# Triangular inverse of the RWKV-7 mixer: unmasked factor, predicated copies, and products 32 columns wide

## The chip, the cores and the metric

The kernel runs on one core of one Trainium2 chip. The metric is device time in microseconds (us): 1589.73 us is the median of three runs of the kernel before (1588.74 to 1590.25).

Engines are named as in the profile: PE (matrix products), PEld (PE's weight loads), DVE (vector), ACT (scalar), POOL (GpSimd) and SP (which only issues transfers here). PSUM is the memory that PE writes, SBUF the one that it reads.

## The reference, cut to what matters

One decoder layer: an input projection, a mixer (RWKV-7 and retention), an output projection, a mixture of experts and a gated embedding. Only the RWKV-7 half of the mixer is touched. Per head, the reference runs a scan over time:

```
def step(S, inp):
    r_t, w_t, k_t, v_t, kk_t, a_t = inp
    sa = einsum('bhvk,bhk->bhv', S, -kk_t)
    S = S * w_t + sa[..., None] * (kk_t * a_t) + v_t[..., None] * k_t
    return S, einsum('bhvk,bhk->bhv', S, r_t)
```

The kernel does it for 128 tokens at a time. Inside such a tile, what token t takes from the earlier tokens s is a strictly triangular 128x128 matrix L per head, and the scan becomes products with the inverse of (1 - L). The inverse is built by doubling: from inverses of diagonal blocks of size b to those of size 2b, in levels j = 0 to 6 with b = 2^j.

## The kernel before, in words

**Stages.** `project` (to about 345 us), `mixer` (345 to about 919 us), `merge`, `route`, `experts` and `finish`, one after the other with barriers between them. The change lies in `mixer`.

**The mixer's loop.** Eight prompt tiles of 128 tokens (t = 0 to 7), then one sample tile of 64 tokens. In the profile they begin at 353, 412, 473, 536, 597, 663, 723, 782 and 837 us. Each engine has its own program, `prologue`, `body(t)` and `epilogue`, and runs it strictly in the written order; semaphores (`Signal`) join them. So every instruction of an engine waits for all those written ahead of it.

**One prompt tile.** PE turns the inputs (`turn`), makes L (`lower`; ACT copies it to `L`, 128x256 for each of two groups g of four heads) and the gram matrices `G`. The two diagonal 64x64 blocks of each L lie on partitions 0 to 63 and 64 to 127. `M` holds the inverse so far and `MT` its transpose. Level 0 is a masked copy into `M` (L1398) and, on POOL, `MT` = L times mask (L1687) plus the unit matrix (L1689). Then, for j = 1 to 5 (`level` of each engine) and for each g:

- POOL multiplies L by the mask of the level and writes `ET` (L1678).
- PE forms X from ET and M (L880). ACT copies X to SBUF (L1158).
- PE forms the products of MT with X (L897, for `M`, not at the last level) and of X with MT (L901, for `MT`), each 8 products of 64x64 by 64x64; as each float32 product is two instructions, a group has 16.
- DVE adds the first product into the even blocks' columns of `M` (L1431) and the second into the odd blocks' columns of `MT` (L1434).

Level 6 joins the two halves.

**What lies between the levels.** DVE, in order: level 2, `chunk` 0, `f_mix` of the next tile (L1320), `chunk` 1, level 3, `f_lora` (L1325), `f_kk1` (L1329 to L1333), `gated_b` (L1509), `scaled_a` (L1513 to L1519), level 4, `f_z`, chunks 2 and 3, `gated_a`, level 5, and then more of the next tile's input and this tile's end. A `chunk` (ACT L195, DVE L200) splits a piece of the expert weights into two halves for a later stage; ACT issues its transfers (`swap`). POOL, in order: `first` (levels 0 and 1), level 2, `norms` of the tile before (L1711, L1713), levels 3 and 4, `scaled_b` (L1719 to L1723), `f_rn` (L1674), level 5, `diagonal` (L1700, L1701), `tail` (L1705, L1707).

**The sample tile** has only levels 1 and 2. DVE starts it with `ret_spread` (eight L1539), then L1398 and the grams; PE's products with the stored state (`sample_in`, L1008 and L1016) stand ahead of level 1 and wait for the grams.

Of the kernel before, what the change touches and what calls it, by code (L numbers as in the profile page):

```python
# [99 lines left out]
EARLY_CHUNKS = CHUNKS - TILE_CHUNKS * (NT - 1)  # L100
C_READY, V2_READY, O_READY = 2, 16, 25


def shape_constants():
# [28 lines left out]
    for kind in range(2):  # L133
        ok = np.ones((P, P), bool) if kind == 0 else (s // DS == t // DS) & (s < TS) & (t < TS)
        for q in range(3):
            mc[kind, :, MC_GRAM + q * P:MC_GRAM + (q + 1) * P] = ok & ((s < t) if q == 1 else (s <= t))
        for h in range(HB):
            dec = np.where(s <= t, np.exp(lg[h] * np.maximum(t - s, 0)), 0.0) * NK ** -0.5
            at = MC_D + (h % 2 * 2 + h // 2) * P
            mc[kind, :, at:at + P] = dec * ok  # L140
        def compact(x):
            return np.concatenate([x[:HALF, :HALF], x[HALF:, HALF:]], 0)

        for j in range(LEVELS - 1):
            b = 1 << j
            up = ok & (s // (2 * b) == t // (2 * b)) & (s // b % 2 == 0) & (t // b % 2 == 1)
            mc[kind, :, MC_LVL + j * HALF:MC_LVL + (j + 1) * HALF] = compact(up)
            if j == 0:
                mc[kind, :, MC_M0:MC_M0 + HALF] = compact(up.T)
# [287 lines left out]
class Arena:  # L437
# [3 lines left out]
    PARTS = (("sh", SHIFT_W), ("curB", IN_W - SHIFT_W), ("fc", FC_N), ("bt", WA), ("kt", WA), ("gate", WA), ("kh", HB * NK),  # L441
             ("wlo", WA), ("wga", WA), ("mc", MC_N), ("mtu", HA * HALF))

# [41 lines left out]
def mixer(nc, const, arena, proj, fconst, s0T_d, r0_d, yT_d, wkv_p, ret_p, wkv_s, ret_s, w_out, wo_in, wx, ws, sorted_h):  # L485

    signals = []
    with ExitStack() as ctx:
# [50 lines left out]
        scT = sb("scT", [P, HB, P])  # L539
        ET_all, M_all, MT_all, X_all = (sb(n, [P, HA, HALF]) for n in ("ET", "M", "MT", "X"))  # L540
        L, ET, M, MT, X = ([z[:, 4 * g:4 * g + 4] for g in range(2)] for z in (L_all, ET_all, M_all, MT_all, X_all))
        MTu = [z.rearrange("p (h t) -> p h t", h=HA) for z in (sb("mtu", [P, HA * HALF]), arena.part["mtu"])]
# [144 lines left out]
        def _(sp):  # L687
# [61 lines left out]
        def _(pe):  # L749
# [108 lines left out]
            def scores(t):  # L858
# [241 lines left out]
        def _(act):  # L1100
# [212 lines left out]
        def _(dve):  # L1313
# [77 lines left out]
            def lowers(t, c):  # L1391
# [277 lines left out]
        def _(pool):  # L1669
# [5 lines left out]

            def mask_e(t, g, j, c):
                m = c[:, MC_LVL + j * HALF:MC_LVL + (j + 1) * HALF].unsqueeze(1).broadcast_to([P, 4, HALF])
                tt(ET[g][:], L[g][:], m, ALU.mult).then_inc(et_g.sem, 1)  # L1678

            def first(t, c):  # L1680

                m0 = c[:, MC_LVL:MC_LVL + HALF].unsqueeze(1).broadcast_to([P, 4, HALF])
                for g in range(2):
                    pool.wait_ge(l_a.sem, l_a.at(t, g + 1))
                    mask_e(t, g, 1, c)
                for g in range(2):
                    tt(MT[g][:], L[g][:], m0, ALU.mult).then_inc(mt0_g.sem, 1)  # L1687
                    pool.wait_ge(mt0_g.sem, mt0_g.at(t, 2 * g + 1))
                    tt(MT[g][:], MT[g][:], eye_c.unsqueeze(1).broadcast_to([P, 4, HALF]), ALU.add).then_inc(mt0_g.sem, 1)  # L1689

            def level(t, j, c):
                for g in range(2):
                    pool.wait_ge(x_p.sem, x_p.at(t, 2 * (j - 2) + g + 1))
                    mask_e(t, g, j, c)

# [29 lines left out]
            def start():  # L1725
                nc.gpsimd.memset(halves[:], -0.5).then_inc(half_set.sem, 1)
                nc.gpsimd.memset(one[:], 1.0).then_inc(half_set.sem, 1)
                nc.gpsimd.memset(zero[:], 0.0).then_inc(half_set.sem, 1)
                pool.wait_ge(half_set.sem, 3)
                const.wait(pool)  # L1730
                f_rn(0)

            def body(t, u, i):
                first(t, mc)
                level(t, 2, mc)
                if later(t, 1):
                    norms(t - 1)
                level(t, 3, mc)
                level(t, 4, mc)
                if later(t, 1):  # L1740
                    scaled_b(t - 1)
                f_rn(t + 1)
                level(t, 5, mc)
                diagonal(t)
                tail(t, u)

            def end():
                first(NT, mcs)
                level(NT, 2, mcs)
                norms(NT - 1)  # L1750
# [1095 lines left out]
```

## Time and profile before

| | us |
|---|---|
| median of 3 runs | 1589.73 |
| profiled execution, its own time | 1575.79 |
| its span, first to last instruction | 1574.1 |
| PE busy | 1306.7 (83%) |
| DVE busy | 920.8 (58%) |
| ACT busy | 468.6 (30%) |
| POOL busy | 395.7 (25%) |
| POOL L1678, `ET`, 80 of them | 83.7 |

The shares are means over stages. Slices of the span (39 us each) show PE at 90% or more in the first eight, in the projection, and between 60% and 80% in the mixer, where DVE lies between 60% and 80% too. The profile's chain of what ended last covers only the last stages, so the mixer has to be read by its own stretches.

### The profile page before, as it was taken

Reading aid. Unit: us, or ns where it says so; the run is one execution under the profiler, and the core shown is the slowest. Engines: PE = TensorE matmul, PEld = TensorE weight load, DVE = VectorE, ACT = ScalarE, POOL = GpSimd, SP = SyncE. Lnnn points to the kernel's source line nnn. Section 1 sums busy time; section 2 is a strip of 40 time slices with the busy share of each in tenths; the row PEclk is TensorE's granted clock in tenths of the full one; section 3 lists DMA queues with packets and bytes.
Section 4 is the critical chain, followed back from the end, with each engine's and each line's share of the span. In section 5 each row is a group of like instructions: output and inputs, shape, how many; then the busy total and the mean of one; then the engine's idle time right before and its main releaser. Section 6 shows DMA issues by size and latency. Waiting matters only on the chain. (4 is left out here: it accounts for less than half of the span.)

```text
span 1574.1 us, 31690 instructions
## 1 busy us (share of the span) xinstructions
PE 1306.7 (83%) x12154; PEld 822.3 (52%) x12155; DVE 920.8 (58%) x1534; ACT 468.6 (30%) x801; POOL 395.7 (25%) x455
## 2 busy tenths in 40 slices
PE   6999999947788786877878949981699999976987
PEld 3555566626666675666667525440355555533443
DVE  5466545447787786786876854443143333436785
ACT  3233334323333333333422122220132322322232
POOL 0022222203435245254352101114100000012331
PEclk9999999969888988898997669995799999998999
DMA  9899999989533434425220433318889887333431
GB/s 388 308 368 373 374 332 321 332 300 384 184 113 137 167 109 166 167 77 188 93 79 15 152 134 121 112 68 349 337 329 345 339 347 289 120 131 123 143 128 54
DMA packets 108940, 338.17 MB, mean 215 GB/s; under 512 B 9745, under 2 KB 43153, under 8 KB 106393
## 3 DMA queue, kind: packets, MB, share of 16 engines
q1 hardware_dynamic: 63000, 168.42, 28.6%
q0 software_dynamic: 31136, 114.57, 20.3%
q10 hardware_dynamic: 14688, 53.48, 9.5%
q8 instruction: 92, 1.51, 0.4%
q14 instruction: 24, 0.19, 0.0%
HBM read 203.53 MB, written 132.94 MB: 214 GB/s over the span
## 5 line engine op out<-in xcount | busy, mean ns | idle before, releaser
L317 PE MATMUL pj_ps<-pj_wh,pj_xh 128*128 128x448 f16 (+1 forms) x576 | 196.2, 341 | 14.3 <-DVE pj_wl L200 14.3
L317 PE MATMUL pj_ps<-pj_wl,pj_xh 128*128 128x448 f16 (+1 forms) x576 | 196.1, 341 | 0.0
L317 PE MATMUL pj_ps<-pj_wh,pj_xl 128*128 128x448 f16 (+1 forms) x576 | 196.1, 340 | 0.0
L2291 PE MATMUL ex_ps<-ex_w,ex_xh 128*128 x512 | 153.5, 382 | 3.3 <-issue 1.7
L200 DVE SCALAR_TENSOR_TENSOR pj_xT<-pj_xT 128x1024 f16<-128x1024 f32 x61 | 74.7, 1225 | 77.6 <-ACT pj_xT L195 77.4
L1678 POOL TENSOR_TENSOR mx_ET<-mx_L,arena 128x256 f32<-128x256 f32 x80 | 83.7, 1067 | 120.7 <-ACT mx_L L1148 110.3
L195 ACT ACTIVATE pj_xT<-pj_xT 128x1024 f16<-128x1024 f32 x61 | 64.3, 1054 | 136.0 <-DMA pj_xT<-in_wx 113.3
L2291 PE MATMUL ex_ps<-ex_w,ex_xl 128*128 x256 | 97.5, 381 | 0.0
L2397 DVE SCALAR_TENSOR_TENSOR ex_th<-ex_th,ex_ps 128x256 f32<-128x256 f32 x32 | 13.5, 421 | 131.3 <-ACT ex_th L2355 131.3
L897 PE MATMUL mx_ps<-mx_X,mx_MT 64*64 64x64 f32 x1312 | 67.5, 250 | 25.2 <-ACT mx_X L1158 22.7
L2597 PE MATMUL fi_gate<-h_rows,fi_hh 128*128 128x512 f16 x288 | 87.1, 385 | 1.4 <-DVE fi_hl L200 1.4
L317 PEld LDWEIGHTS pj_ps<-pj_wh,pj_xh 128*128 128x128 f16 x576 | 56.5, 98 | 59.1 <-issue 14.6
L880 PE MATMUL mx_ps<-mx_M,mx_ET 64*64 64x64 f32 x1344 | 56.9, 236 | 36.5 <-POOL mx_ET L1678 26.2
L2291 PEld LDWEIGHTS ex_ps<-ex_w,ex_xh 128*128 128x128 f16 x512 | 50.3, 98 | 58.1 <-issue 5.3
L317 PEld LDWEIGHTS pj_ps<-pj_wh,pj_xl 128*128 128x128 f16 x576 | 56.6, 98 | 45.5 <-issue 0.9
L317 PEld LDWEIGHTS pj_ps<-pj_wl,pj_xh 128*128 128x128 f16 x576 | 56.5, 98 | 45.3 <-issue 0.7
L880 PEld LDWEIGHTS mx_ps<-mx_M,mx_ET 64*64 64x64 f32 x1344 | 50.2, 148 | 52.4 <-issue 51.1
L334 POOL DMA_DIRECT2D pj_xT<-in_wx x61 | 32.5, 533 | 178.6 <-DMA ws<-pj_xT 151.9
L2307 PE MATMUL ex_ps<-arena,ex_hidh 128*128 x256 | 76.1, 379 | 1.2 <-DVE ex_hidl L200 1.2
L897 PEld LDWEIGHTS mx_ps<-mx_X,mx_MT 64*64 64x64 f32 x1312 | 58.0, 162 | 34.6 <-issue 34.5
L424 DVE SCALAR_TENSOR_TENSOR arena<-pj_ps,pj_mus 128x448 f32<-128x448 f32 x72 | 41.5, 620 | 57.1 <-PE pj_ps L317 57.1
L1897 PE MATMUL mg_ps<-mg_woh,mg_yh 128*128 128x512 f16 x144 | 56.0, 389 | 15.2 <-DVE mg_yl L200 15.2
(447 smaller groups left out, 2901.6 us busy)
## 6 DMA issues: line engine op xcount, KB each, us to landing
ex_w<-ws SPq DMA_DIRECT2D x16, 2048.0 KB, 10.0
pj_xT<-in_wx POOLq DMA_DIRECT2D x61, 512.0 KB, 6.2
ws<-pj_xT POOLq DMA_DIRECT2D x61, 512.0 KB, 6.8
mx_s0T<-in_wx ACTq DMA_DIRECT2D x35, 512.0 KB, 5.1
ws<-mx_r ACTq DMA_DIRECT2D x35, 512.0 KB, 3.4
sorted_h<-mx_zero SPq DMA_DIRECT2D x32, 512.0 KB, 8.7
arena<-ws SPq DMA_DIRECT2D x16, 1024.0 KB, 13.7
ex_x<-sorted_h POOLq DMA_DIRECT2D x32, 512.0 KB, 8.2
```

Source lines behind the costliest of these rows:

```text
L195: return act.activation(hi, x, ACT.Copy, scale=scale)
L200: return dve.scalar_tensor_tensor(lo, x, scale, hi, ALU.mult, ALU.subtract)
L317: mm = nc.tensor.matmul(bank[b][:, 0:width], x[:, m, k], packed(y, u, mixed)[:, k], start=(k == 0 and n == 0), stop=(k == KD - 1 and n == 2))
L334: pool.dma_start(raw[c % ring], wx[c]).then_inc(raw_in[c % ring], 16)
L424: nc.vector.scalar_tensor_tensor(stage[b][:, k], bank[b][:, 0:SLICE_M], 1.0 / W_SCALE, mus[:, k, s * SLICE_M:(s + 1) * SLICE_M], ALU.mult, ...
L880: m = mm(B[2 + g][c, h * HALF:(h + 1) * HALF], ET[g][c, h], M[g][c, h], start=True, stop=True)
L897: m = mm(B[4 + g][c, h * HALF:(h + 1) * HALF], MT[g][c, h], X[g][c, h], start=True, stop=True)
L1678: tt(ET[g][:], L[g][:], m, ALU.mult).then_inc(et_g.sem, 1)
L1897: m = nc.tensor.matmul(B[2 * u + half][:], x[u][:, k], w[:, k, 512 * half:512 * half + 512], start=(k == 0 and n == 0), stop=(k == KD - 1 ...
L2291: m = mm(B[u][:], a[u][:, k], w, start=(k == 0 and n == 0), stop=(k == KD - 1 and n == 2))
L2307: m = mm(B[5 + half][:], a[u][:, f], w, start=(f == 0 and n == 0), stop=(f == NF - 1 and n == 2))
L2597: m = nc.tensor.matmul(bank[:], x[:, k], w[:, k, cols], start=(k == 0 and n == 0), stop=(k == blocks - 1 and n == 2))
```

## The change

L is no longer masked: the products take the whole L, and what lies outside the blocks of a level is kept out by a predicated copy at the end of the chain, which writes only the elements that a mask selects. `ET`, its signals and POOL's `first`, `mask_e` and `level` are gone.

- PE, all levels: the moving operand is only the even blocks' columns of `M` or `X`, or the odd ones' of `MT`: 32 columns instead of 64. The weights stay 64x64, and the number of products stays.
- ACT: X's copy is 128x128 instead of 128x256, into the even columns of `X`, which POOL sets to zero once at the start.
- DVE: the additions L1431 and L1434 become predicated copies (each behind a `nop` that carries its wait). After L1398, two more predicated copies (128x256) write L's level 0 into `MT`.
- POOL: `eye`, one copy of the unit matrix into `MT` (128x512), for the next tile, behind `tail`; `norms`, `scaled_b` and `f_rn` move up.
- The masks shrink (five masks of 64 columns become two of 32, with one column for each pair of blocks); two small parts keep the arena's size.

```
+        eye_g = sig("eye_g", 1)                  # in place of mt0_g and et_g
...
 PE level:
-                    pe.wait_ge(et_g.sem, et_g.at(t, n + g + 1))
                     if j == 1:
+                        pe.wait_ge(l_a.sem, l_a.at(t, g + 1))
...
-  m = mm(B[2 + g][c, h * HALF:(h + 1) * HALF], ET[g][c, h], M[g][c, h], start=True, stop=True)
+  m = mm(B[2 + g][c, h * side:(h + 1) * side], L[g][c, h], even(M[g][c, h], j), start=True, stop=True)
...
-  m = mm(B[4 + g][c, h * HALF:(h + 1) * HALF], MT[g][c, h], X[g][c, h], start=True, stop=True)
+  m = mm(B[4 + g][c, h * side:(h + 1) * side], MT[g][c, h], even(X[g][c, h], j), start=True, stop=True)
...
-  m = mm(B[6 + g][c, h * HALF:(h + 1) * HALF], X[g][c, h], MT[g][c, h], start=True, stop=True)
+  m = mm(B[6 + g][c, h * side:(h + 1) * side], X[g][c, h], odd(MT[g][c, h], j), start=True, stop=True)
 ACT level:
-  cp(X[g][:], B[2 + g][:, 0:4 * HALF].rearrange(...)).then_inc(x_a.sem, 1)
+  even = X[g].rearrange("p h (n two b) -> p h n two b", two=2, b=1 << j)[:, :, :, 0]
+  cp(even, B[2 + g][:, 0:2 * HALF].rearrange("p (h n b) -> p h n b", h=4, b=1 << j)).then_inc(x_a.sem, 1)
 DVE lowers, behind the two copies into M:
+                dve.wait_ge(eye_g.sem, eye_g.at(t))
+                for g in range(2):
+                    dve.wait_ge(l_a.sem, l_a.at(t, g + 1))
+                    dve.nop(nofuse=True)
+                    nc.vector.copy_predicated(MT[g][:], up, L[g][:]).then_inc(m0_d.sem, 1)
 DVE level:
-  tt(x, half(B[4 + g][:, 0:4 * HALF], 0), x, ALU.add).then_inc(m_d.sem, 1)
+  dve.nop(nofuse=True)
+  nc.vector.copy_predicated(half(M[g], 0), own(MC_MM), product(B[4 + g], 0)).then_inc(m_d.sem, 1)
...
-  tt(x, half(B[6 + g][:, 0:4 * HALF], 1), x, ALU.add).then_inc(mt_d.sem, 1)
+  dve.nop(nofuse=True)
+  nc.vector.copy_predicated(half(MT[g], 1), own(MC_MT), product(B[6 + g], 1)).then_inc(mt_d.sem, 1)
 POOL:
+            def eye(t):
+                if later(t, 1):
+                    pool.wait_ge(mt_p.sem, mt_p.at(t - 1))
+                pool.nop(nofuse=True)
+                nc.gpsimd.tensor_copy(MT_all[:], eye_c.unsqueeze(1).broadcast_to([P, HA, HALF])).then_inc(eye_g.sem, 1)
...
             def body(t, u, i):
-                first(t, mc)
-                level(t, 2, mc)
                 if later(t, 1):
                     norms(t - 1)
-                level(t, 3, mc)
-                level(t, 4, mc)
-                if later(t, 1):
                     scaled_b(t - 1)
                 f_rn(t + 1)
-                level(t, 5, mc)
                 diagonal(t)
                 tail(t, u)
+                eye(t + 1)
```

## Rows read from the trace of the kernel before

**Rows 1.** Busy time by stretch, tile t = 2; columns: engines, PE clock, DMA share, GB/s
```profile
472.70:535.30 62.60, 49.50 (x888) 41.48 (x886) 49.38 (x90) 22.72 (x47) 26.26 (x24) 0.85 0.41 147
```

**Rows 2.** Waits, all prompt tiles (345 to 837 us); us in total, times, longest
```profile
PE mx_ps L880 <- POOL mx_ET L1678: 26.2, 12, 4.4
...
DVE mx_M L1431 <- PE mx_ps L897: 20.5, 24, 2.7
...
DVE mx_MT L1434 <- PE mx_ps L901: 13.0, 26, 2.7
```

**Rows 3.** Timeline of DVE, tile t = 2, levels 3 and 4; start, duration, [idle before]
```profile
487.94 2.59 DVE L1320 TENSOR_TENSOR arena<-arena,mx_past 128x1792 f32<-128x1792 f32 x1
...
493.27 0.29 DVE L1431 TENSOR_TENSOR mx_M<-mx_ps,mx_M 128x128 f32<-128x128 f32 x1 [1.07 <-PE mx_ps L897]
...
495.83 0.29 DVE L1434 TENSOR_TENSOR mx_MT<-mx_ps,mx_MT 128x128 f32<-128x128 f32 x1 [0.56 <-PE mx_ps L901]
496.04 1.21 DVE L1325 TENSOR_SCALAR arena<-arena 128x128 f32<-128x128 f32 x1
...
501.42 0.69 DVE L1517 TENSOR_TENSOR mx_y<-mx_y,mx_vec 128x512 f32<-128x512 f32 x1
502.15 1.10 DVE L1519 TENSOR_TENSOR mx_y<-mx_y,mx_t 128x512 f32<-128x512 f32 x1
503.17 0.28 DVE L1431 TENSOR_TENSOR mx_M<-mx_ps,mx_M 128x128 f32<-128x128 f32 x1
503.37 0.28 DVE L1434 TENSOR_TENSOR mx_MT<-mx_ps,mx_MT 128x128 f32<-128x128 f32 x1
```

**Rows 4.** Timeline of POOL and PE, tile t = 2, level 3
```profile
487.93 5.54 POOL L1678 TENSOR_TENSOR mx_ET<-mx_L,arena 128x256 f32<-128x256 f32 x4
...
488.80 0.89 PE L880 MATMUL mx_ps<-mx_M,mx_ET 64*64 64x64 f32 x16 [2.58 <-POOL mx_ET L1678]
...
495.90 1.26 POOL L1723 TENSOR_TENSOR mx_y<-mx_y,mx_vec 128x512 f32<-128x512 f32 x1
```

**Rows 5.** Timeline of DVE and PE: t = 4 around level 3, t = 7 level 2
```profile
617.58 0.29 DVE L1431 TENSOR_TENSOR mx_M<-mx_ps,mx_M 128x128 f32<-128x128 f32 x1 [2.73 <-PE mx_ps L897]
...
619.82 0.22 DVE L1325 TENSOR_SCALAR arena<-arena 128x128 f32<-128x128 f32 x1
...
797.43 0.21 PE L901 MATMUL mx_ps<-mx_MT,mx_X 64*64 64x64 f32 x1 [2.88 <-issue]
```

**Rows 6.** Timeline of DVE: last wait of level 5 in t = 7
```profile
815.94 0.29 DVE L1434 TENSOR_TENSOR mx_MT<-mx_ps,mx_MT 128x128 f32<-128x128 f32 x1 [0.56 <-PE mx_ps L901]
```

**Rows 7.** Timeline of PE's weight loads: level 3 of t = 2, and the sample tile
```profile
493.74 1.00 PEld L897 LDWEIGHTS mx_ps<-mx_X,mx_MT 64*64 64x64 f32 x16
494.60 1.00 PEld L901 LDWEIGHTS mx_ps<-mx_MT,mx_X 64*64 64x64 f32 x16
...
847.61 6.91 PEld L1016 LDWEIGHTS mx_ps<-mx_arT,mx_s0T 64*64 64x64 f32 x128 [4.10 <-DVE mx_G L1403]
```

**Rows 8.** Busy time of these two stretches, with PE's clock
```profile
492.10:496.00 3.90, 3.90 (x80) 3.90 (x78) 1.15 (x5) 0.73 (x3) 3.74 (x5) 0.51 0.89 289
...
847.60:854.60 7.00, 6.99 (x128) 6.91 (x128) 0.00 (x0) 0.00 (x0) 0.00 (x0) 0.50 0.01 2
```

**Rows 9.** Timeline of DVE in the sample tile: `ret_spread`, L1398, a tiny operation
```profile
836.97 2.94 DVE L1539 TENSOR_TENSOR mx_past<-mx_curB,mx_mcs 64x512 f32<-64x512 f32 x3
...
844.37 0.67 DVE L1539 TENSOR_TENSOR mx_e<-mx_curB,mx_mcs 64x512 f32<-64x512 f32 x1
844.97 0.76 DVE L1398 COPY_PREDICATED mx_M<-mx_mcs,mx_ps 128x256 f32<-128x256 uint32 x2
...
868.29 0.17 DVE L1456 TENSOR_SCALAR mx_var<-mx_var 128x4 f32<-128x4 f32 x1
```

**Rows 10.** Timeline, tile t = 2: DVE's first gram, and POOL's copy in `diagonal`
```profile
476.35 1.95 DVE L1403 TENSOR_TENSOR mx_G<-mx_ps,arena 128x384 f32<-128x384 f32 x4 [2.42 <-PE mx_ps L856]
...
509.04 0.67 POOL L1700 COPY arena<-mx_MT 128x512 f32<-128x512 f32 x1 [5.20 <-DVE mx_MT L1434]
```

More of the change, by code:

```diff
@@ L80 @@
 MC_LVL = MC_M0 + HALF
-MC_EYE = MC_LVL + (LEVELS - 1) * HALF
+MC_MM = MC_LVL + HALF
+MC_MT = MC_MM + HALF // 2
+MC_EYE = MC_MT + HALF // 2
 MC_CDEC = MC_EYE + HALF
@@ L101, with pair_at @@
 C_READY, V2_READY, O_READY = 2, 16, 25
+def pair_at(j):
+    return HALF // 2 - HALF // (1 << j)
 def shape_constants():
@@ L142, in compact @@
             return np.concatenate([x[:HALF, :HALF], x[HALF:, HALF:]], 0)
-        for j in range(LEVELS - 1):
+        up = ok & (s // 2 == t // 2) & (s % 2 == 0) & (t % 2 == 1)
+        mc[kind, :, MC_LVL:MC_LVL + HALF] = compact(up)
+        mc[kind, :, MC_M0:MC_M0 + HALF] = compact(up.T)
+        valid = (np.arange(P) < (P if kind == 0 else TS))[:, None]
+        row = np.arange(P)[:, None] % HALF
+        for j in range(1, LEVELS - 1):
             b = 1 << j
[L146 to L149, printed above, removed]
+            pairs = HALF // (2 * b)
+            own = valid & (row // (2 * b) == np.arange(pairs)[None, :])
+            mc[kind, :, MC_MM + pair_at(j):MC_MM + pair_at(j) + pairs] = own & (row // b % 2 == 1)
+            mc[kind, :, MC_MT + pair_at(j):MC_MT + pair_at(j) + pairs] = own & (row // b % 2 == 0)
         mc[kind, :, MC_EYE:MC_EYE + HALF] = compact(s == t)
@@ L441 @@
     PARTS = (("sh", SHIFT_W), ("curB", IN_W - SHIFT_W), ("fc", FC_N), ("bt", WA), ("kt", WA), ("gate", WA), ("kh", HB * NK),
-             ("wlo", WA), ("wga", WA), ("mc", MC_N), ("mtu", HA * HALF))
+             ("wlo", WA), ("wga", WA), ("mc", MC_N), ("mtu", HA * HALF), ("rest", HALF + P // 8))
     def __init__(self, nc, ctx):
@@ L539, in mixer @@
         scT = sb("scT", [P, HB, P])
-        ET_all, M_all, MT_all, X_all = (sb(n, [P, HA, HALF]) for n in ("ET", "M", "MT", "X"))
-        L, ET, M, MT, X = ([z[:, 4 * g:4 * g + 4] for g in range(2)] for z in (L_all, ET_all, M_all, MT_all, X_all))
+        M_all, MT_all, X_all = (sb(n, [P, HA, HALF]) for n in ("M", "MT", "X"))
+        L, M, MT, X = ([z[:, 4 * g:4 * g + 4] for g in range(2)] for z in (L_all, M_all, MT_all, X_all))
         MTu = [z.rearrange("p (h t) -> p h t", h=HA) for z in (sb("mtu", [P, HA * HALF]), arena.part["mtu"])]
@@ L560, in mixer @@
         rv_spread = [past[0:TS, 512 * n:512 * n + 512] for n in range(3)] + [z[0:TS] for z in (kk, kp, t3, ga, e3)]
-        u_spread = [z[0:TS].rearrange("p a t -> p (a t)") for z in (X_all, ET_all, M_all)] + [z[0:TS] for z in (e1, e2)] + [spread[:, n] for n in range(3)]
+        u_spread = [z[0:TS].rearrange("p a t -> p (a t)") for z in (X_all, L_all, M_all)] + [z[0:TS] for z in (e1, e2)] + [spread[:, n] for n in range(3)]
         s0T = sb("s0T", [P, DB, 4, NA])
@@ L597, in mixer @@
         s0_d = sig("s0_d", 2)
-        m0_d = sig("m0_d", 2)
+        m0_d = sig("m0_d", 4)
         m_d = sig("m_d", 2 * MASKED)
@@ L713, in _ @@
             load(1, 1, 0)
-            sp.wait_ge(half_set.sem, 3)
+            sp.wait_ge(half_set.sem, 4)
             for j in range(SLOTS // P):
@@ L865, in scores, with even, odd @@
                 m.then_inc(sc_p.sem, 1)
+            def even(x, j):
+                return x.rearrange("p (n two b) -> p n two b", two=2, b=1 << j)[:, :, 0]
+            def odd(x, j):
+                return x.rearrange("p (n two b) -> p n two b", two=2, b=1 << j)[:, :, 1]
             def level(t, j, last=LEVELS - 1, between=None):
-                n = 2 * (j - 1)
+                n, side = 2 * (j - 1), HALF // 2
+                if j == 1:
+                    pe.wait_ge(half_set.sem, 4)
                 for g in range(2):
-                    pe.wait_ge(et_g.sem, et_g.at(t, n + g + 1))
                     if j == 1:
+                        pe.wait_ge(l_a.sem, l_a.at(t, g + 1))
                         pe.wait_ge(m0_d.sem, m0_d.at(t, g + 1))
@@ L889, in level @@
                     if j == 1:
-                        pe.wait_ge(mt0_g.sem, mt0_g.at(t, 2 * g + 2))
+                        pe.wait_ge(m0_d.sem, m0_d.at(t, 2 + g + 1))
                     else:
@@ L1150, in level @@
             def level(t, j, between=None):
+                if j == 1:
+                    act.wait_ge(half_set.sem, 4)
                 for g in range(2):
@@ L1398, in lowers @@
                     nc.vector.copy_predicated(M[g][:], m0, B[6 + g][:, 0:4 * HALF].rearrange("p (h t) -> p h t", t=HALF)).then_inc(m0_d.sem, 1)
+                up = c[:, MC_LVL:MC_LVL + HALF].bitcast(U32).unsqueeze(1).broadcast_to([P, 4, HALF])
+                dve.wait_ge(eye_g.sem, eye_g.at(t))
[3 more added lines that the diff above has]
+                    nc.vector.copy_predicated(MT[g][:], up, L[g][:]).then_inc(m0_d.sem, 1)
             def grams(t, q, c):
@@ L1420, in level, with product, own @@
             def level(t, j, c, last=LEVELS - 1):
+                b, pairs = 1 << j, HALF >> (j + 1)
                 def half(x, side):
-                    return x.rearrange("p (n two b) -> p n two b", two=2, b=1 << j)[:, :, side]
+                    return x.rearrange("p h (n two b) -> p h n two b", two=2, b=b)[:, :, :, side]
+                def product(bank, side):
+                    return bank[:, 0:2 * HALF].rearrange("p (h n b) -> p h n b", h=4, b=b)
+                def own(at):
+                    at += pair_at(j)
+                    return c[:, at:at + pairs].bitcast(U32).unsqueeze(1).unsqueeze(3).broadcast_to([P, 4, pairs, b])
                 for g in range(2):
@@ L1674, in f_rn @@
                 tt(rn[:], ss[:], halves[:, 0:HA], ALU.pow).then_inc(rn_g.sem, 1)
[L1676 to L1694, printed above, removed]
+            def eye(t):
[3 more added lines that the diff above has]
+                nc.gpsimd.tensor_copy(MT_all[:], eye_c.unsqueeze(1).broadcast_to([P, HA, HALF])).then_inc(eye_g.sem, 1)
             def diagonal(t):
@@ L1728, in start @@
                 nc.gpsimd.memset(zero[:], 0.0).then_inc(half_set.sem, 1)
-                pool.wait_ge(half_set.sem, 3)
+                nc.gpsimd.memset(X_all[:], 0.0).then_inc(half_set.sem, 1)
+                pool.wait_ge(half_set.sem, 4)
                 const.wait(pool)
+                eye(0)
                 f_rn(0)
             def body(t, u, i):
-                first(t, mc)
-                level(t, 2, mc)
                 if later(t, 1):
                     norms(t - 1)
-                level(t, 3, mc)
-                level(t, 4, mc)
-                if later(t, 1):
                     scaled_b(t - 1)
                 f_rn(t + 1)
-                level(t, 5, mc)
                 diagonal(t)
                 tail(t, u)
+                eye(t + 1)
             def end():
-                first(NT, mcs)
-                level(NT, 2, mcs)
                 norms(NT - 1)
```

5 lines of the change are left out of this document (removed).

## The prediction

> **What bounds the kernel now.** The profile's own chain ends in the last stages and says nothing of the mixer, so I read the mixer by stretches, then its waits, then DVE's timeline through one tile. In the stretch of tile t = 2 the reader is to see DVE busy 49.4 us of 62.6, as busy as PE, and POOL at only 26.3 [rows 1]. DVE is the thinner cover: from its scores at 482.8 us to the end of the tile it runs without a hole except at the levels of the inverse. The waits say how large those holes are: over the eight prompt tiles DVE waits 20.5 us for the product of `M` and 13.0 us for that of `MT`, 33.5 us together, and PE waits 26.2 us for POOL's `ET` [rows 2]. The timeline joins the two. In t = 2 POOL's four masks for levels 3 and 4 take 5.54 us, and X's product waits 2.58 us for the first of them [rows 4]; at the end of that chain DVE comes back from `f_mix` and a chunk, and finds level 3's products late by 1.07, 0.56, 0.56 and 0.57 us (the first and the last of the four stand in [rows 3]).
>
> By level and tile (gaps in DVE's timeline) the 33.5 us are these:
> - Level 3, t = 1 to 6, 24 waits: 2.76, 2.76, 2.47, 3.89, 2.13 and 3.83, together 17.8 us (first and last of t = 2 in [rows 3], the longest of t = 4 in [rows 5]).
> - Level 5, 16 waits in t = 0 and 3 to 7: 10.3 us (the last of them, 0.56, in [rows 6]).
> - t = 0, levels 2 and 4: 2.4 us.
> - t = 7, level 2: 3.0 us, of which 2.71 is a stall of PE's own issue, behind no engine [rows 5].
>
> Everything that DVE does later in the tile, and the next tile's start, which waits for DVE's last chunk, follows that time, and the mixer ends in a barrier. So a microsecond off DVE's line is a microsecond off the kernel.
>
> **The change part by part.**
>
> *POOL's masks go.* Then X's product of level 3 waits only for `M` of level 2. In t = 2 that is ready at 486.4 us, the first product of X would be copied at about 487, and the second copy, which stands behind ACT's `swap`, at about 489.5; even at half clock (0.86 us for a group of 16, below) all four product groups are done by 491.5. DVE arrives from its second chunk at 492.2. So level 3's wait goes whole: **-17.8 us**, and 0.3 for t = 7.
>
> *Collisions of POOL and DVE.* Where both work on SBUF, one stands still: L1519 takes 1.10 us under a mask where its like takes 0.69, seven times (t = 1 to 7) [rows 3]: -2.9. `scaled_b` (L1719 to L1723) now hits the operations behind level 3: L1325 takes 1.21 us beside L1723, and 0.22 where it is alone [rows 3 to 5]; six such in all come to 5.1 us. Without the masks `scaled_b` starts some 5 us earlier, under `f_mix` and the chunk, where the masks are now (`f_mix` 2.59 [rows 3], against 2.02 where it came first); there it takes the masks' place at their price, so the 5.1 go, and only t = 7, where the masks missed `f_mix`, pays 0.6. In t = 0, which has no `scaled_b`, 1.1 go. `eye` is new: it runs at about 520 us in t = 2, when DVE works on two SBUF operands. Its form is that of L1700, 0.67 us [rows 10]; I take 0.41, a collision's price from L1519, eight times: +3.3. Net **-5.2 us** (-2.9 - 5.1 + 0.6 - 1.1 + 3.3).
>
> For `eye` the Trainium skill has a rule, SBUF — State Buffer, "Who interferes with whom": a DVE instruction with two SBUF inputs and a GpSimd one that reads SBUF lock each other out for the whole instruction. By it `eye` could cost its full 0.67, 5.4 us in all, and the sum would be 2.1 us smaller.
>
> *Additions become predicated copies, each with a `nop`.* The addition is 0.28 us long, and the next starts 0.20 behind it [rows 3]. A predicated copy of twice the elements takes 0.76 for two, so 0.38 at most [rows 9]: per element no dearer. The `nop` has one witness: L1398 stands behind two met waits and a `nop`, and starts 0.60 us after an L1539 began that is 0.67 long [rows 9]; the `nop` costs nothing there. From above: an instruction that does almost nothing lasts 0.17 [rows 9], and a broken overlap loses 0.08 (0.28 less 0.20), 0.25 together. I take 0, the only row with a `nop`.
>
> *Two more copies at the tile's start.* At most 0.38 each behind L1398. DVE then waits 2.42 us for the grams [rows 10], so they are hidden in every prompt tile (the shortest such gap is 1.7). They wait for L's copies, done at 472.9, and for `eye`, 15 us earlier. Without that cover they would cost 0.8 a tile, 6 us.
>
> *Half the columns on PE.* The trace has no product of 64x64 weights with 32 columns. At half clock a group of 16 instructions with 64 columns takes 0.86 us, 53 ns each [rows 7, 8]. The nearest row with fewer columns is L1016: the same weights, 16 columns, 128 instructions in 6.9 us, 54 ns each, at the same clock [rows 7, 8]. So the weight loads pace them, and I take no gain. The other end is half the time, 0.43 us a group. What stays with no gain is level 5's 10.3 us and the 2.4 us of t = 0, where PE alone is late. ACT's narrower copies of X (0.37 us now) lie beside.
>
> *POOL's order.* `norms` and `scaled_b` now stand first and wait for DVE's `norms1`, as before; `eye` stands behind `tail`, and nothing is queued behind it until the next tile's `norms`.
>
> *Sample tile.* Its eight L1539 take 8.0 us (836.97 to 844.97) because POOL builds `ET` and `MT` beside them; the last, alone, steps 0.60 [rows 9]. Eight at 0.60 are 4.8: -3.2. The two new copies stand ahead of the grams with nothing to hide them: +0.7 (L1398's pair steps 0.66). L1016 waits for those grams, 4.10 us [rows 7]: **-2.5 us**. PE's pause ahead of L1016 shrinks from 4.0 to 1.5 us. L1016 now runs at 1.2 GHz from end to end [rows 8], after that pause; before it PE was at 2.4. If the clock holds, 3.5 of 7.0 us go, and something of level 1 behind it. From 0 to 4, I take **-2.5**.
>
> *Start, constants, arena.* POOL's zeroing of X and the first `eye` run before the first L; the smaller masks are loaded during the projection. Nothing.
>
> **Sum.** -17.8 - 0.3 - 5.2 - 2.5 - 2.5 = -28.3 us. The profiled execution took 1575.79 us, 13.9 less than the median of the runs, so 1547.5 on its own scale; on that of the runs 1589.73 - 28.3 = **1561.4 us**.
>
> **The rivals.**
> - *PE gets faster too.* If a 32-column product takes half, level 5's wait and that of t = 0 shrink by up to 10.3 + 2.4 us, say 10: 1551 us. For it: those gaps follow PE's pace exactly, 0.56 us each [rows 6]. Against it: L1016. The Trainium skill, TensorE: Matmul & The Clock Gate, "Back-to-back issue gap", has the gap as N/1.2 ns on the cold clock, N the columns; by that alone the products would halve, and L1016's 16 columns at 54 ns disagree.
> - *Another wait takes the place of POOL's.* X's second copy stands behind ACT's store and fetch of a chunk, and PE may still be at half clock. If level 3 stays as late as now, only 5.2 + 2.5 are won: 1582 us. For it: PE is at 1.2 GHz through level 3 now [rows 8]. Against: by the times above PE is done 0.7 us before DVE comes (491.5 against 492.2).
> - *The copies cost more than the additions: slower.* There are 16 copies with a `nop` a tile on DVE's line behind level 1, 128, and some six in the sample tile. At 0.25 us each that is 33 us against 28.3: 1594 us. It decides from 0.21 us each. For it: the new forms have masks with a repeated inner element and runs of two elements at level 1's pairs. Against: L1398, whose mask is repeated over heads, and the `nop` ahead of it.
> - *Nothing.* If about half of that price is paid and level 3 keeps part of its wait, the two cancel: within 3 us.
>
> **How the numbers follow.** Forecast as above, 18 to 40 us faster: 0.60. PE faster too: 0.13. Another wait: 0.14. Slower by the copies: 0.08. Nothing: 0.05. A difference of 0.2%, 3.2 us, is what a measurement of this kernel can tell. Faster: 0.60 + 0.13 + 0.14 = 0.87; same 0.05; slower 0.08. The range of the likeliest alone is 1550 to 1572. The range of 8 in 10 takes in PE's halving below, with L1016 at full clock beside it, 1546, and the wait that returns above, 1584; the copies' full price lies outside.
>
> **What would show it.** Right: DVE's level 3 without waits in t = 1 to 6; L1325 at about 0.2 us and L1519 at 0.69; L1539 at 0.60 apart; product groups still 0.86 us at half clock; copies 0.20 apart. Wrong: copies 0.3 us apart or more; level 3 products still behind DVE's chunk, released by ACT's X; groups of 0.43 us.

## The result, and the profile after

The changed kernel takes **1624.07 us** (1622.95 to 1624.69, 4 runs), the kernel before 1589.24 us beside it: a ratio of 1.0234, 95% interval 1.0189 to 1.028. Forecast were 1561.4 us, from 1546 to 1584: the change loses 34.8 us where 28.3 were to be won. The profiled run of after took 1624.25 us, span 1622.6. Two runs of experiment 2 that took over 1.5% longer than the fastest of their kernel count as slow and stand outside its median and ratio.

DVE did what was forecast, PE did not. The page of after: engine, busy us (share of the span) and instructions; then the clock granted to PE, in tenths, in 40 slices, and the same row of before.

```profile
PE 1402.9 (86%) x12154; PEld 889.5 (55%) x12155; DVE 919.3 (57%) x1552; ACT 461.3 (28%) x801; POOL 302.7 (19%) x345
...
PEclk9999999965876857668577559995699999997999
...
PEclk9999999969888988898997669995799999998999
```

PE has the same number of instructions as before and half the columns in its most frequent ones, and is busy 96 us longer (1306.7 before); DVE's time is the same to 2 us; POOL is rid of 93 us. In the eight prompt tiles (slices 10 to 21 of either row) PE's clock was 8 and 9 tenths before, and now is 5 to 8.

DVE's timeline of t = 2, the answer to [rows 3] (start, duration, [idle before and what ended it]):

```profile
497.17 2.87 DVE L1341 TENSOR_TENSOR arena<-arena,mx_past 128x1792 f32<-128x1792 f32 x1
...
502.17 0.28 DVE L1467 COPY_PREDICATED mx_M<-arena,mx_ps 128x128 f32<-128x128 uint32 x1
502.37 0.28 DVE L1470 COPY_PREDICATED mx_MT<-arena,mx_ps 128x128 f32<-128x128 uint32 x1
...
502.96 0.50 DVE L1346 TENSOR_SCALAR arena<-arena 128x128 f32<-128x128 f32 x1
...
515.85 0.30 DVE L1467 COPY_PREDICATED mx_M<-arena,mx_ps 128x128 f32<-128x128 uint32 x1 [0.56 <-PE mx_ps L915]
516.71 0.30 DVE L1470 COPY_PREDICATED mx_MT<-arena,mx_ps 128x128 f32<-128x128 uint32 x1 [0.55 <-PE mx_ps L919]
...
524.44 0.68 DVE L1475 COPY arena<-mx_ps 64x512 f32<-64x512 f32 x1 [2.86 <-PE mx_ps L940]
```

Level 3 has no wait left, the copies stand 0.20 us apart, nop and mask included, and by the end of level 4 DVE is 4.1 us ahead of before (26.75 us after the tile's first copy, against 30.8). Then two copies of level 5 wait, and the copy behind level 6 waits 2.86 us for PE, which before it hardly did. Over the prompt tiles, DVE's waits (us in total, times, longest):

```profile
DVE mx_mean L1481 <- PE mx_ps L1071: 24.6, 7, 4.0
DVE arena L1475 <- PE mx_ps L940: 22.8, 8, 2.9
...
DVE mx_M L1467 <- PE mx_ps L915: 13.4, 17, 2.7
...
DVE mx_MT L1470 <- PE mx_ps L919: 9.6, 20, 0.6
```

The first two, 47 us, are new (0.4 us before). So the time went to PE, from level 5 to the chunk. Why PE is late there stands in the windows of t = 2 (stretch; busy us and instructions of PE, its weight loads, DVE, ACT, POOL; then PE's granted clock, DMA share, GB/s):

```profile
491.00:495.00 4.00, 3.94 (x120) 3.71 (x117) 3.72 (x10) 1.92 (x5) 0.47 (x1) 1.00 0.02 4
495.00:499.00 4.00, 3.67 (x81) 3.39 (x78) 3.97 (x8) 1.68 (x4) 3.92 (x4) 0.71 0.19 76
499.00:503.00 4.00, 2.23 (x43) 2.12 (x42) 4.00 (x7) 0.46 (x2) 3.92 (x2) 0.50 0.56 190
...
511.00:515.00 4.00, 3.57 (x69) 3.46 (x68) 4.00 (x7) 1.55 (x4) 0.00 (x0) 0.50 0.01 4
...
519.00:523.00 4.00, 4.00 (x22) 2.38 (x21) 2.50 (x4) 1.34 (x3) 0.00 (x0) 0.50 0.00 0
...
527.00:531.00 4.00, 4.00 (x17) 3.64 (x16) 3.93 (x9) 0.86 (x3) 0.34 (x1) 0.52 0.51 154
531.00:535.00 4.00, 3.90 (x65) 3.18 (x65) 2.05 (x2) 0.94 (x2) 2.98 (x3) 1.00 0.73 246
```

The kernel before, the same part of t = 2:

```profile
491.00:495.00 4.00, 3.74 (x70) 3.77 (x72) 1.81 (x4) 0.73 (x3) 3.92 (x5) 0.50 0.98 351
495.00:499.00 4.00, 2.34 (x53) 2.02 (x50) 2.74 (x5) 1.12 (x4) 2.08 (x2) 0.88 0.49 156
499.00:503.00 4.00, 4.00 (x68) 3.57 (x68) 3.86 (x7) 2.22 (x4) 3.49 (x3) 0.57 0.01 4
503.00:507.00 4.00, 2.39 (x59) 1.76 (x57) 4.00 (x9) 1.76 (x4) 0.83 (x1) 1.00 0.00 0
```

The clock falls to 1.2 GHz (0.50) between 496 and 497 us and stays there until about 531 us, through levels 3 to 6, the decay sums and the first products of the chunk. Before, in this part of the tile, it was down twice, from about 489 to 496 us and from about 499 to 503 us. Mind what PE did ahead of the fall: 120 instructions in 4 us, 3.94 us counted as busy; 96 of the 120 were 32-column products. Behind them came one pause of 0.29 us and level 3's first product, in which the clock fell. PE's timeline shows that the narrow products are no faster than the wide ones at either clock (groups of 16):

```profile
493.81 0.63 PE L919 MATMUL mx_ps<-mx_MT,mx_X 64*64 64x32 f32 x16
494.28 0.64 PE L915 MATMUL mx_ps<-mx_X,mx_MT 64*64 64x32 f32 x16
...
498.01 1.10 PE L919 MATMUL mx_ps<-mx_MT,mx_X 64*64 64x32 f32 x16
498.86 1.10 PE L915 MATMUL mx_ps<-mx_X,mx_MT 64*64 64x32 f32 x16
...
522.43 1.97 PE L940 MATMUL mx_ps<-mx_MT,mx_X 64*64 64x64 f32 x16
```

One group follows the other by 0.47 us at the full clock (493.81 to 494.28) and by 0.85 at half (498.01 to 498.86), as the 0.86 of 64 columns at half clock [rows 7]; 64 columns at the full clock take 0.47 too (experiment 7). Half the columns in the same time: PE streams half as much, and looks as busy.

### The profile page after: what moved, and what is told of

Read it like the earlier page. It is cut to its first block and busy times, and to the rows that moved or that the text cites. A ratio compares the mean times of both kernels' runs of the same rounds, so it can differ in the third digit from the quotient of the medians.

```text
span 1622.6 us, 31728 instructions
## 1 busy us (share of the span) xinstructions
PE 1402.9 (86%) x12154; PEld 889.5 (55%) x12155; DVE 919.3 (57%) x1552; ACT 461.3 (28%) x801; POOL 302.7 (19%) x345
## 5 line engine op out<-in xcount | busy, mean ns | idle before, releaser
L915 PE MATMUL mx_ps<-mx_X,mx_MT 64*64 64x32 f32 x1312 | 73.4, 259 | 12.2 <-ACT mx_X L1179 9.3
L898 PE MATMUL mx_ps<-mx_M,mx_L 64*64 64x32 f32 x1344 | 65.8, 253 | 16.8 <-DVE mx_M L1467 10.5
L898 PEld LDWEIGHTS mx_ps<-mx_M,mx_L 64*64 64x64 f32 x1344 | 60.1, 174 | 36.1 <-issue 34.9
L915 PEld LDWEIGHTS mx_ps<-mx_X,mx_MT 64*64 64x64 f32 x1312 | 65.1, 181 | 23.1 <-issue 23.1
L919 PE MATMUL mx_ps<-mx_MT,mx_X 64*64 64x32 f32 x1344 | 74.9, 260 | 0.0
L2291 PE MATMUL ex_ps<-ident,ex_x 128*128 128x128 f32 x256 | 34.1, 277 | 40.1 <-DMA ex_x<-sorted_h 40.1
```

Source lines behind the costliest of these rows:

```text
L898: m = mm(B[2 + g][c, h * side:(h + 1) * side], L[g][c, h], even(M[g][c, h], j), start=True, stop=True)
L915: m = mm(B[4 + g][c, h * side:(h + 1) * side], MT[g][c, h], even(X[g][c, h], j), start=True, stop=True)
L919: m = mm(B[6 + g][c, h * side:(h + 1) * side], X[g][c, h], odd(MT[g][c, h], j), start=True, stop=True)
L2291: m = nc.tensor.transpose(B[2 + half][:, q * P:(q + 1) * P], x[w][:, k * P:(k + 1) * P], ident[:])
```

## The experiments

**Theory A.** The 32-column products stream too little, so the chip grants PE 1.2 GHz; PE, which had time to spare beside DVE, has none at that clock. **Rival B:** the predicated or strided copies cost the time. **Rival C:** the clock falls because POOL's waits are gone and PE's work is bunched otherwise. **Rival D:** the stride of what PE reads, or the place of the results, does it.

Each ratio below is against the kernel before on the same chip (medians of 1582 to 1584 us there).

**1. The width alone put back** (`wide`).

```diff
-mm(B[2+g][c, h*side:(h+1)*side], L[g][c, h], even(M[g][c, h], j), ...)
+mm(B[2+g][c, h*HALF:(h+1)*HALF], L[g][c, h], M[g][c, h], ...)
 # the products of M and MT likewise; ACT and DVE read the even or odd columns of the wide result
```

> The changed kernel with its three products 64 columns wide again; the copies of ACT and DVE still take only the even or odd blocks' columns, so their elements, the predicated copies, the free POOL and the instruction counts stay. Theory A (32-column products do half the work at the same pace, 0.85 us for 16 at half clock, so that the chip lets PE's clock fall to 1.2 GHz behind level 2 and keeps it there through level 6): the granted clock in the mixer comes back from 0.7 to 0.85 or more, the waits of DVE for levels 3, 6 and the output go, and the time comes to what was forecast for the rest of the change, 1555 to 1570 us. Rival C (the clock falls because POOL's masks are gone and PE's work comes in denser bursts with other pauses): clock stays near 0.7, 1615 to 1630 us. Rival B (the predicated copies and strided copies are the cost): no change, about 1624 us.

Measured: **1559.06 us** (1557.48 to 1562.16, 5 runs), ratio 0.9847 (0.9825 to 0.9869), 24.7 us faster than before. Same copies, same POOL, same instruction counts: B and C are out. Its windows, t = 1 and t = 2 whole, and three stretches of t = 2:

```profile
411.95:470.98 59.03, 48.65 (x879) 40.50 (x879) 50.51 (x93) 21.98 (x46) 16.78 (x11) 0.88 0.42 148
470.98:529.96 58.98, 48.67 (x879) 40.35 (x879) 50.32 (x92) 21.95 (x46) 16.42 (x11) 0.88 0.42 152
...
487.00:491.00 4.00, 1.30 (x38) 1.06 (x33) 4.00 (x4) 0.70 (x3) 3.92 (x2) 0.87 0.70 241
491.00:495.00 4.00, 3.88 (x60) 3.47 (x62) 3.27 (x9) 2.21 (x5) 1.65 (x2) 0.50 0.79 269
495.00:499.00 4.00, 4.00 (x76) 3.17 (x74) 3.90 (x10) 1.13 (x3) 1.29 (x1) 0.77 0.01 2
```

Here too the clock falls, but behind a pause (PE 1.30 us busy of 4), and level 4's wide products bring it back within 6 us. The same two tiles of the changed kernel:

```profile
418.05:483.01 64.96, 57.38 (x879) 46.25 (x879) 49.30 (x93) 22.02 (x47) 16.23 (x11) 0.74 0.39 141
483.01:552.98 69.97, 59.72 (x879) 48.72 (x879) 49.18 (x93) 22.07 (x46) 15.88 (x11) 0.70 0.42 152
```

The eight prompt tiles take 472.5 us in `wide`, 530.2 in the changed kernel, 491.5 before.

**2. The width alone changed in the kernel before** (`before_narrow`), in two of the three products; POOL's masks and DVE's additions stay.

```diff
-mm(B[4+g][c, h*HALF:(h+1)*HALF], MT[g][c, h], X[g][c, h], ...)
+mm(B[4+g][c, h*side:(h+1)*side], MT[g][c, h], even(X[g][c, h], j), ...)
-mm(B[6+g][c, h*HALF:(h+1)*HALF], X[g][c, h], MT[g][c, h], ...)
+mm(B[6+g][c, h*side:(h+1)*side], X[g][c, h], odd(MT[g][c, h], j), ...)
 # X's product stays 64 wide; DVE's additions read the 32 columns in one piece
```

> The kernel before, with POOL's masks and the additions on DVE kept, but the products of M and MT only 32 columns wide (X's odd columns are zero there, so they are left out of M's product, and MT's even ones are not needed); X's product stays 64 wide. Theory A: two thirds of the columns are gone that the change leaves out, so the clock falls in the mixer from 0.88 to 0.75 or less and the kernel takes 1600 to 1640 us, slower than before by 10 to 50 us. Rivals B and C: the columns are not the cause, no change within 5 us of the kernel before, clock 0.85 to 0.9.

Measured: **1622.66 us** (median of 4 runs, 1605.62 to 1623.53; two more took 1632.67 and 1639.8), ratio 1.0214 (1.0167 to 1.0261). Within the intervals this alone loses as much as the whole change. Its tiles t = 1 and t = 4:

```profile
412.76:474.83 62.07, 51.84 (x879) 43.13 (x879) 49.54 (x90) 22.72 (x46) 26.27 (x25) 0.80 0.40 141
...
606.47:681.39 74.92, 60.80 (x879) 49.63 (x879) 47.87 (x91) 22.70 (x46) 26.42 (x25) 0.68 0.39 143
```

The same 879 instructions of PE stand in a tile of 62 us and in one of 75, at a granted clock of 0.80 and of 0.68.

**3. One of the three products wide** (`x_wide`: the first edit of experiment 1 without the other two).

> The changed kernel with only the product X (the first of the three of each level) 64 columns wide; the products of M and MT stay 32 wide. Theory A with a cost that goes with the columns left out: a third of the way, about 1600 us, clock about 0.75. Theory A with a switch: either still 1620 us (clock 0.7) or all of it back (1565 us, clock 0.87), in some tiles the one and in some the other. Rivals B and C: no change, 1615 to 1630 us.

Measured: **1603.57 us** (1593.45 to 1616.12, 6 runs), ratio 1.0131 (1.009 to 1.0172). The median is a quarter (by the ratios) to a third (in us) of the way from the changed kernel to `wide`, but not because every tile is: t = 1 and t = 2 of one run are

```profile
412.44:471.85 59.41, 49.26 (x879) 40.60 (x879) 50.52 (x92) 21.96 (x46) 16.81 (x11) 0.87 0.41 145
471.85:542.35 70.50, 58.56 (x879) 47.29 (x879) 49.19 (x93) 22.06 (x46) 15.87 (x11) 0.72 0.42 156
```

Three tiles of the eight are as fast as in `wide` (59 us), the other five take 62 to 71: a tile keeps the clock or loses it for a good part. That is the switch; it would also explain the wide spread of the runs, which is not shown.

**4 and 5. Width by level** (`wide12`: levels 1 and 2 wide; `wide345`: levels 3 to 5 wide).

```diff
+wide = j <= 2            # wide345: j >= 3
+side = HALF if wide else HALF // 2
 # at the wide levels ACT and DVE read the wide results as in experiment 1
```

> The changed kernel with the products of levels 1 and 2 alone 64 columns wide, those of levels 3 to 5 are 32 wide. The clock falls at the end of level 2 in the changed kernel (t = 2, 496 us). Theory A, if what PE did in levels 1 and 2 brings the fall: clock 0.85, 1570 us. Theory A, if the narrow products behind the fall keep the clock down: clock about 0.7, 1605 to 1625 us. Rivals B and C: 1615 to 1630 us.

> The changed kernel with the products of levels 3 to 5 alone 64 columns wide, those of levels 1 and 2 are 32 wide: the other half of wide12 (1621 us). If the narrow products behind the fall keep the clock down and those of levels 1 and 2 do no harm: as wide, 1556 to 1568 us. If the narrow products of levels 1 and 2 bring the fall and the wide ones bring the clock back within a level, as they did in wide (0.52 at 493 to 497 us, 1.00 behind it): 1565 to 1590 us. If both halves are needed: above 1600 us.

Measured: `wide12` **1620.73 us** (1614.54 to 1622.53, 6 runs), ratio 1.0229 (1.0205 to 1.0254), and `wide345` **1569.22 us** (1565.86 to 1577.4, 6 runs), ratio 0.9922 (0.9891 to 0.9953). By the ratios the narrow products of levels 3 to 5 cost some 60 us over `wide`, those of levels 1 and 2 some 12. In levels 3 to 5 PE pauses for DVE, and the clock dips there in `wide` too (0.50 in its windows above); the wide products lift it again, and the narrow ones don't. Windows of t = 2, first `wide345`, then `wide12`:

```profile
480.00:484.00 4.00, 3.94 (x120) 3.71 (x118) 3.72 (x11) 1.31 (x5) 0.00 (x0) 1.00 0.02 4
484.00:488.00 4.00, 3.40 (x98) 2.96 (x94) 3.97 (x9) 2.02 (x3) 3.78 (x4) 1.00 0.05 17
...
496.00:500.00 4.00, 4.00 (x48) 2.61 (x44) 3.35 (x8) 1.06 (x1) 1.38 (x1) 0.50 0.03 9
500.00:504.00 4.00, 2.95 (x82) 2.61 (x82) 3.66 (x5) 1.55 (x4) 0.00 (x0) 0.92 0.02 4
```

```profile
499.00:503.00 4.00, 1.92 (x32) 1.81 (x32) 4.00 (x4) 0.62 (x3) 3.92 (x2) 0.70 0.65 234
...
527.00:531.00 4.00, 4.00 (x16) 3.64 (x16) 3.97 (x9) 1.28 (x3) 0.00 (x0) 0.50 0.40 132
```

The first row is the stretch that stood ahead of the fall in the changed kernel, with the same 96 narrow products. Here the clock holds behind it, and level 3 is wide. So in this tile the narrow products of levels 1 and 2 alone don't bring the fall.

**6. Same stride, 64 columns** (`wide_strided`).

```diff
-mm(B[2+g][c, h*HALF:(h+1)*HALF], L[g][c, h], M[g][c, h], ...)
+mm(B[2+g][c, h*HALF:(h+1)*HALF], L[g][c, h], M[g][c, h].rearrange("p (n two b) -> p two n b", ...), ...)
 # the products of M and MT likewise; ACT and DVE take their 32 columns in one piece
```

> The kernel with 64-column products again (the run called wide, 1559 us), but each product reads its 64 columns in the order even blocks, then odd blocks, so that PE reads with the stride that the 32-column products have and DVE and ACT take 32 columns in one piece. Theory A (the number of columns decides): 1555 to 1565 us, clock in the mixer 0.85 or more. Rival D (it was the stride in what PE reads, or the place in PSUM, and not the number of columns): 1600 to 1625 us, clock about 0.7.

Measured: **1557.39 us** (1553.74 to 1563.98, 4 runs), ratio 0.9837 (0.9805 to 0.9869). The stride is out. The place of the results in PSUM is not: in every run it went with the width, pieces of 32 columns for narrow products and of 64 for wide ones.

**7. Columns from elsewhere, beside the wide products** (`wide_hold`).

```diff
 level(t, 3)
+for _ in range(4):
+    mm(B[2][:, 4*HALF:8*HALF], ident[:], mcs[:, 0:4*HALF], start=True, stop=True)   # nothing reads it
 level(t, 4, between=...)
```

> The run called wide, with four more products of 128x128 weights and 256 columns, whose result nothing reads, put on PE between levels 3 and 4, where PE waits up to 2.6 us for DVE and the clock falls (t = 2: 0.62 and 0.52 between 489 and 497 us). Theory A's other side (what PE streams decides the clock, whatever it is): the clock through level 4 stays at 1.00 in most tiles, level 4's groups of 16 take 0.5 to 0.6 us instead of 0.9. The time moves little, since DVE finds level 4 done in most tiles anyway: 1553 to 1562 us. Rival (the filler only adds to PE's line): clock as in wide, 1560 to 1572 us.

Measured: **1558.47 us** (1552.77 to 1564.45, 6 runs), ratio 0.9857 (0.9827 to 0.9888): no different from `wide` in time, as expected, but the clock answers. Windows of t = 2 around level 4, and two of its product groups:

```profile
486.00:490.00 4.00, 3.07 (x40) 2.48 (x40) 4.00 (x2) 0.72 (x3) 3.84 (x3) 1.00 0.74 266
490.00:494.00 4.00, 2.56 (x68) 2.27 (x70) 3.27 (x10) 1.93 (x5) 1.65 (x2) 1.00 0.68 226
494.00:498.00 4.00, 2.76 (x62) 1.89 (x60) 3.90 (x10) 1.31 (x2) 1.75 (x1) 1.00 0.11 42
```

```profile
493.48 0.66 PE L919 MATMUL mx_ps<-mx_MT,mx_X 64*64 64x64 f32 x16
493.95 0.66 PE L915 MATMUL mx_ps<-mx_X,mx_MT 64*64 64x64 f32 x16
```

1.00 throughout where `wide` had 0.50 to 0.87. Over the whole kernel the mean granted clock is 0.911 to 0.925 in its six runs, and 0.901 to 0.909 in the five of `wide`. PE is *less* busy in these 12 us (8.39 us and 170 instructions, the added ones among them, against 9.19 us and 174 in `wide`), since they ran at the full clock. And the group of 64 columns takes 0.47 us there, the same as that of 32.

**8. Columns from elsewhere, beside the narrow products** (`narrow_fill`: the changed kernel with three such products behind level 2 and four behind level 3).

> The changed kernel with its 32-column products as they are, and seven products of 128x128 weights and 256 columns without a reader on PE: three between levels 2 and 3, four between levels 3 and 4, about 3 us of PE's line a tile at full clock. Theory A in its general form (what PE streams decides the clock; the columns left out can be put in anywhere near): the fall at the end of level 2 (t = 2: 496 us) comes later or not at all in most tiles, mixer clock 0.8 or more, 1570 to 1600 us, in spite of more work on PE. Rival (only the products' own columns or their spacing matter, fillers just lengthen PE's line): clock about 0.7 and 1625 to 1650 us.

Measured: **1612.35 us** (1600.61 to 1613.63, 6 runs), ratio 1.0173 (1.0137 to 1.0209), a miss of the range on its slow side. The direction is theory A's: more work on PE, and the prompt tiles take 516.8 us, against 530.2, at a clock of 0.76 to 0.84, against 0.69 to 0.74 (the whole kernel's ratio overlaps with the changed one's at the edges). But two short groups of fillers a tile don't replace what the products leave out. The tile t = 2:

```profile
485.11:551.77 66.66, 59.65 (x894) 48.19 (x894) 49.58 (x92) 22.07 (x46) 16.40 (x11) 0.79 0.39 137
```

**9. MT's identity on ACT, not on POOL** (`wide_eye`, on top of `wide`).

```diff
 # POOL
-    nc.gpsimd.tensor_copy(MT_all[:], eye_c...)        # behind tail
 # ACT, behind its last chunk; waits for level 6 and for POOL's diagonal
+    cp(MT_all[:], eye_c...).then_inc(eye_g.sem, 1)
```

> The run called wide, with MT's identity written by ACT behind its last chunk instead of by POOL behind its tail, where it stands beside three operations of DVE with two operands in SBUF. Theory (POOL's copy costs DVE 0.4 to 0.56 us a tile, nine times): 3 to 5 us faster than wide, 1554 to 1556 us, with L1388 at 0.69 us instead of 1.09 in t = 2. Rival (ACT's 0.6 us delays the next tile's first copies by as much, or the collision was paid in a wait anyway): 1558 to 1561 us.

Measured: **1555.4 us** (1551.88 to 1558.87, 6 runs), ratio 0.9832 (0.9806 to 0.9859). The median is 3.7 us under that of `wide`, on another chip (2.4 by the ratios), and the intervals overlap: that this kernel is faster than `wide` is not shown by the time. The rows show what DVE gains. L1388 of `wide` (t = 2), and the same operation in this kernel, L1396:

```profile
514.84 1.09 DVE L1388 SCALAR_TENSOR_TENSOR mx_e<-mx_kk,mx_e 128x512 f32<-128x512 f32 x1
```

```profile
515.97 0.68 DVE L1396 SCALAR_TENSOR_TENSOR mx_e<-mx_kk,mx_e 128x512 f32<-128x512 f32 x1
```

POOL's copy beside it had cost 0.41 us. Over the eight prompt tiles DVE is busy 391.5 us instead of 395.3.

**10. Both** (`wide_both`: experiments 7 and 9 together).

> 64-column products, MT's identity on ACT (wide_eye, 1555.4 us) and the four products without a reader between levels 3 and 4 (wide_hold, 1558.5 us) together. If the two add up (3.7 and 0.6 us below wide's 1559.1): 1553 to 1556 us, clock through level 4 at 1.00, and faster than the kernel before by 25 to 30 us. Rival (the filler costs as much as the clock returns): as wide_eye or 1 to 2 us slower.

Measured: **1559.46 us** (1555.88 to 1560.32, 6 runs), ratio 0.9845 (0.9816 to 0.9873). This is outside the 1553 to 1556 us expected if the gains add up; they don't, and against `wide` and `wide_eye` alone nothing can be told apart. The best version is `wide_eye` by its median, 26.8 us below the kernel before and 69 below the changed one.

## Why the prediction was wrong

**The step that failed** is "Half the columns on PE". It took from L1016 that weight loads pace the products and booked "no gain", 0 us, with half the time as the other end. The pace was right at both clocks (0.47 and 0.85 us a group). What was missing is that the clock is not a given: the step priced the columns at whatever clock the profile of before had. The runs put in its place a loss of about 60 us (34.8 lost by the change and 24.7 won by `wide`, each against the kernel before on its chip), and of 34 (by the ratio) to 39 us (1622.66 less 1583.77) in the kernel before, where X stayed wide. The row that could have warned was in hand: L1016, 128 products of 16 columns, ran at 0.50 from end to end, 7.0 us without a pause [rows 8]. I put that down to the pause ahead of it. In `wide` that pause is 2.4 us instead of 4.0, and the line is as slow:

```profile
L1034 PE MATMUL mx_ps<-mx_arT,mx_s0T x128: 263/264/283, 829.9 to 836.7; 64*64 64x16 f32 x128
```

6.8 us for 128. In the changed kernel no pause stands ahead of that line. There the clock fell at about 886 us with PE busy throughout, in the 64 products of 8 columns (L1026, 883.3 to 887.8 us) that come first:

```profile
882.00:884.00 2.00, 2.00 (x31) 1.91 (x32) 2.00 (x4) 0.36 (x1) 0.00 (x0) 1.00 0.04 8
884.00:886.00 2.00, 2.00 (x40) 2.00 (x38) 2.00 (x6) 0.00 (x0) 0.00 (x0) 0.95 0.00 0
886.00:888.00 2.00, 2.00 (x22) 1.98 (x24) 1.50 (x4) 0.12 (x1) 0.00 (x0) 0.50 0.00 0
```

So "L1016's clock holds", -2.5 us, failed as well: here PE, busy with few columns, lost its clock without a pause and did not get it back in the 6.8 us of the line.

**"A microsecond off DVE's line is a microsecond off the kernel"** held only while PE had slack. PE was busy 49.5 of 62.6 us [rows 1] at a clock of 0.85; no rival of the prediction had PE's later stages at half clock. The rival "slower by the copies' price" had the right sign with the wrong mechanism.

**POOL's masks, -17.8 and -0.3 us: right.** In `wide` DVE's waits for the products of M and MT are 5.7 and 6.8 us, 12.5 in all, against 33.5 [rows 2]: -21.0. In t = 2 PE is done with level 3 at 488.5 us in `wide`, 2 us before DVE comes (490.7).

**Copies and nop, 0 us: right** behind level 1, 0.20 us apart as the additions. At level 1, with runs of two elements, they last 0.43 and 0.48 us (0.24 apart).

**Collisions, -5.2 us: wrong.** Those that were to go went: the last scaling (L1519 before) takes 4.8 us in seven tiles instead of 7.7, the first steps of `f_kk1` (L1329 before) 5.4 instead of 7.4. But POOL's scaling, moved under `f_mix` and the second chunk, doesn't cost there what the masks did: `f_mix` takes 22.1 us instead of 19.0 over eight tiles, the chunks 48.4 instead of 45.8, and the step of `f_scale` that was L1363, beside POOL's tail and `eye`, 10.6 instead of 8.0. Summed over all of DVE's operations that changed, copies aside, the prompt tiles pay 2.6 us more than before. `eye` was booked at 3.3; experiment 9 gives 3.8 (395.3 less 391.5). In the sample tile, L1539's eight take 5.4 us instead of 8.4, -3.0 of the -3.2 forecast.

**The sum.** Over the prompt tiles -21.0 and +2.6 make -18.4, and `wide`'s tiles are 19.0 us shorter (472.5 against 491.5). As a whole the rest of the change is worth 24.7 us, against 28.3 forecast; the prediction was a fair one of `wide`, and not of this kernel. That it comes so near is in part luck: the masks were worth 2.9 more than booked (-21.0 against -18.1), the collisions 7.8 less and L1016 2.5 less, and 3.3 of the 24.7 are in none of these terms.

The Trainium skill, TensorE: Matmul & The Clock Gate, "LDWEIGHTS (loading the stationary operand)", puts a load of weights with P columns at about P/1.2 ns, 53 for 64. The trace agrees at 1.2 GHz (0.85 us for 16 is 53 ns each) and not at 2.4 GHz (0.47 us for 16 is 29 ns each). The Trainium skill, TensorE: Matmul & The Clock Gate, "Back-to-back issue gap", which the prediction set against L1016, gives N/1.2 ns for a product by itself; for a stream of loads and products it has both set the pace, and the trace agrees (53 ns at 32 columns as at 64). The Trainium skill, TensorE: Matmul & The Clock Gate, "What's actually happening", says that the clock is set by how busy PE has been recently. In the traces the profile's busy time is no measure of that: 3.94 us of 4 ahead of the fall here, 2.56 of 4 at a held 1.00 in experiment 7.

**What stays open.** That the loss of clock and time comes with the 32-column form of the products, and not with the copies, POOL's order or the stride, is shown from both sides (experiments 1, 2, 6). That it is the number of columns and not the place of the results is argued: the 8-column products above and the added products of experiment 7, which changed the clock, speak for it. Nor are columns the whole rule: from 516.5 to 526.2 us of t = 2 the changed kernel issued no narrow product, but three of 128x128 weights and 512 columns (two instructions each) and two groups of 64 columns, PE was busy throughout, and the clock stayed at 0.50. Why one tile of `x_wide` keeps the clock and the next loses it was not settled, nor how much must be streamed, nor why the columns that fillers add were worth less than those of the products.

## What to carry to other kernels

Where groups of products last as long with half the columns, as here (0.47 and 0.85 us), leaving columns out saves nothing and can cost the clock: before narrowing a product, look whether its group gets shorter, and at the granted clock of rows that already stream little. An engine's slack is slack at the clock of the trace; price the other level for the stages behind. When an edit has several parts, the one booked at zero deserves its own run.

## What was not expected of the hardware

- PE's granted clock fell to 1.2 GHz with hardly a pause: in t = 2 of the changed kernel behind 120 instructions in 4 us, 96 of them with 32 columns, and a pause of 0.29 us; in its sample tile with PE busy 6.00 of 6 us. Behind as many narrow products it held in t = 2 of `wide345`, where wide products followed.
- Once down, it stayed down for about 34 us in t = 2, with 512-column products in that stretch (L780, L784, L788, 2.07 us for each pair). In `wide` it came back 5.5 us after level 4's wide products began.
- With four added products that nothing reads, PE's busy time in 12 us was smaller (8.39 against 9.19 us, for 170 and 174 instructions).
